# A bound on the index of the expert-row gather in a one-core mixture-of-experts stage

### What does this kernel compute?

```python
def _moe(h, w_router, b_router, w_gate, b_gate, w_up, b_up, w_down, b_down):
    logits = (h @ w_router + b_router).astype(jnp.float32)
    top_val, top_idx = lax.top_k(logits, TOP_K)          # TOP_K = 4 of N_EXP = 32
    top_w = jax.nn.softmax(top_val, axis=-1)
...
    gate = jnp.minimum(xi @ w_gate[e] + b_gate[e], SWIGLU_LIMIT)
    up = jnp.clip(xi @ w_up[e] + b_up[e], -SWIGLU_LIMIT, SWIGLU_LIMIT)
    return ((up + 1.0) * gate * jax.nn.sigmoid(SWIGLU_ALPHA * gate)) @ w_down[e] + b_down[e]
...
    return jax.ops.segment_sum(y[dest] * w_s[:, None], tok_s, num_segments=n_tok)
```

### What was edited?

The gather gets a bound: an index above 559 (`2 * T - 1`) is left out and is no error. To make the empty places fall above it, `rid_i` and `rowf` hold 2r - 1024 in place of 2r, and `hi64` holds 1024 and 1025 in place of 0 and 1. A filled place then has the same index as before, an empty one has 1024 or 1025. `lcol` and `rowf` are both lower by 1024, so the compare for `comb` gives the same. As nothing is written for an empty place any more, DVE zeroes `xg` once before its loop, and POOL waits for that before its iota and the first gather. Later, an empty place holds what an earlier expert left there.

```diff
+NOROW = 1024
...
-            nc.gpsimd.iota(rid_i[:, :], [[2 * P, 3]], 0, 2).then_inc(S["iota3"], 1)
+            nc.gpsimd.iota(rid_i[:, :], [[2 * P, 3]], -NOROW, 2).then_inc(S["iota3"], 1)
...
                 nc.gpsimd.indirect_dma_start(
                     out=xg[:, :], out_offset=None, in_=h_dram.rearrange("r (h n) -> (r h) n", h=2),
-                    in_offset=bass.IndirectOffsetOnAxis(ap=idx[:, 0:1], axis=0)).then_inc(S["xg_in"], 16)
+                    in_offset=bass.IndirectOffsetOnAxis(ap=idx[:, 0:1], axis=0),
+                    bounds_check=2 * T - 1, oob_is_err=False).then_inc(S["xg_in"], 16)
 
             pool.wait_ge(S["h2_stored"], 48)
-            nc.gpsimd.iota(rowi, [[2, T]], 0, 0).then_inc(S["rowi"], 1)
+            pool.wait_ge(S["xg_zero"], 1)
+            nc.gpsimd.iota(rowi, [[2, T]], -NOROW, 0).then_inc(S["rowi"], 1)
             gather(0)
...
             onehot(0, 0)
-            nc.vector.memset(hi64[0:64, :], 0.0).then_inc(S["hi64"], 1)
-            nc.vector.memset(hi64[64:P, :], 1.0).then_inc(S["hi64"], 1)
+            nc.vector.memset(xg[:, :], 0.0).then_inc(S["xg_zero"], 1)
+            nc.vector.memset(hi64[0:64, :], float(NOROW)).then_inc(S["hi64"], 1)
+            nc.vector.memset(hi64[64:P, :], float(NOROW + 1)).then_inc(S["hi64"], 1)
```

### What did one profiled run look like?

One profiled execution on the slowest core, in us unless ns is written; L12 is line 12 of the kernel. 1 busy time (PEld: TensorE's weight loads), 2 busy tenths in 40 slices (PEclk: granted clock), 3 DMA queues, 4 the chain that ended last, 5 costly groups with the idle time before them and its releaser, 6 DMA issues.

```text
span 1463.9 us, 17393 instructions
## 1 busy us (share of the span) xinstructions
PE 1333.3 (91%) x6540; PEld 627.5 (43%) x6540; DVE 540.3 (37%) x1146; ACT 178.4 (12%) x403; POOL 87.6 (6%) x129
## 2 busy tenths in 40 slices
PE   7999999978789599999999899998999899998997
PEld 6775878954374433333333233332333233332332
DVE  2524966737422323333332232332322332322323
ACT  2334113115201000000000000000000000000000
POOL 0000004402200000000000000000000000000000
PEclk9999996988889599999999999999999999999999
DMA  7523974105883895999999999999999999999996
GB/s 238 190 78 119 358 249 147 44 16 163 242 311 144 317 405 227 428 427 427 428 428 425 428 429 426 428 428 427 427 428 427 427 429 427 428 428 428 428 428 271
DMA packets 72923, 488.66 MB, mean 334 GB/s; under 512 B 11065, under 2 KB 15681, under 8 KB 48176
## 3 DMA queue, kind: packets, MB, share of 16 engines
q1 hardware_dynamic: 57576, 450.87, 74.9%
q10 hardware_dynamic: 10032, 20.02, 3.8%
q0 software_dynamic: 5280, 17.31, 3.4%
HBM read 482.35 MB, written 5.92 MB: 334 GB/s over the span
## 4 chain that ended last, share of the span: by engine, by line
DMA 44%; PE 21%; DVE 1%; issue 0%; ACT 0%; DVEq 0%; POOLq 0%; ACTq 0%
DMA wu<-in_w_up 43%; PE bank L1812 18%; PE bank L1822 1%; DMA xg<-h_dram,idx 1%; PE bank L1803 1%; PE bank L1828 1%; PE bank L1862 0%; PE bank L1844 0%; PE bank L1794 0%; DVE u L1965 0%; DVE u L1962 0%; DVE xr L1922 0%; DVE oh L1903 0%; ACT ysb L1892 0%; DVEq L1728 0%
## 5 line engine op out<-in xcount | busy, mean ns | idle before, releaser
L1812 PE MATMUL bank<-wu,xT 128*64 128x512 f32 x992 | 225.2, 598 | 47.3 <-DMA wu<-in_w_up 47.3
L1812 PE MATMUL bank<-wd,hT 128*64 128x512 f32 x1024 | 226.8, 595 | 0.0
L1812 PE MATMUL bank<-wg,xT 128*64 128x512 f32 x992 | 221.2, 599 | 0.0
L502 PE MATMUL bank<-hT,wg 128*128 128x280 f32 x640 | 158.1, 407 | 1.1 <-DVE hT L631 1.1
L1812 PEld LDWEIGHTS bank<-wu,xT 128*64 128x64 f32 x992 | 66.2, 136 | 204.1 <-issue 115.0
L1922 DVE TENSOR_TENSOR xr<-xr,bank 128x512 f32<-128x512 f32 (+1 forms) x198 | 126.2, 677 | 30.8 <-PE bank L1822 27.3
L502 PEld LDWEIGHTS bank<-hT,wg 128*128 128x128 f32 x640 | 123.3, 194 | 31.9 <-DVE hT L631 1.2
L1812 PEld LDWEIGHTS bank<-wd,hT 128*64 128x64 f32 x1024 | 70.7, 137 | 153.9 <-issue 120.8
L1812 PEld LDWEIGHTS bank<-wg,xT 128*64 128x64 f32 x992 | 68.7, 137 | 149.4 <-issue 135.6
L1948 DVE COPY xT<-bank 128x512 f32<-128x512 f32 x32 | 22.1, 691 | 227.4 <-PE bank L1844 227.4
L1822 PE MATMUL bank<-ysb,comb 64*128 64x512 f32 (+1 forms) x384 | 105.3, 626 | 0.8 <-ACT ysb L1892 0.8
(11 more groups left out here) (420 smaller groups left out, 1228.7 us busy)
## 6 DMA issues: line engine op xcount, KB each, us to landing
wd<-in_w_down SPq DMA_DIRECT2D x64, 2048.0 KB, 24.3
wu<-in_w_up SPq DMA_DIRECT2D x62, 2048.0 KB, 26.3
wg<-in_w_gate SPq DMA_DIRECT2D x62, 2048.0 KB, 24.5
wg<-in_w_in ACTq DMA_DIRECT2D x9, 2048.0 KB, 11.2
wd<-in_cache_k SPq DMA_DIRECT2D x64, 256.0 KB, 5.7
wd<-in_cache_v SPq DMA_DIRECT2D x32, 256.0 KB, 3.9
wd<-in_cache_v POOLq DMA_DIRECT2D x32, 256.0 KB, 3.3
wg<-in_w_in SPq DMA_DIRECT2D x2, 2048.0 KB, 12.1
```

The source lines that it names most:

```text
L502: last = mm(ps(b, P, T), w[:, k, P * c:P * c + P], hT[:, k], start=k == 0, stop=k == 7)
L1812: last = mm(bank[b][64 * a:64 * a + 64, :], x[:, k % 4, 64 * (k // 4):64 * (k // 4) + 64], W[buf][:, k, 512 * a:512 * a + 512], start=name ...
```

### What were the times without the change?

| | us |
|---|---|
| median of 3 runs | 1471.04 |
| lowest and highest run | 1468.32, 1473.07 |
| span of the profiled execution (first to last instruction; the page gives no other time of it) | 1463.9 |
| median less span | 7.1 |
| the expert stage within the span, from its first work | 492.8 to the end |

### What happened to the run time?

The kernel now needs 0.57% less time.

Over 7 runs of each kernel the median went from 1468.3 to 1460.2 us: a ratio of 0.9943, 95% interval 0.9919 to 0.9967, or 4.9 to 11.9 us less. The profiled execution of the changed kernel took 1453.8 us and has a span of 1452.1.

A forecast was written before the change was run, and what follows sets the result against it. The kernel was taken as bound by a full DMA stream from about 564.5 us. Terms 0 - 4.7 - 1.0 = -5.7 us took 1471.0 to 1465.3 us, with a range of 1459.8 to 1471.5.

The forecast's parts named there:

- The bound: Whole kernel: the end is when the DMA stream fills, near 564.5 us, plus all the 16 engines carry until 1441.4.
- a DMA share a little under 1.01: Sign in the full stream: lightly loaded engines rest if the busiest sets the pace; 1.01 if all dropped bytes count.
- Part 1: The 30 gathers from 565 us on: empty places are left out, the engine keeping most half rows counts; gain 4.7 us.
- the rival in which all bytes count: Full stream: every dropped byte counts, whichever engine had it; gain 9.0 plus up to 1.5 us, 1460.5 us; chance 0.26.
- that of eight consecutive places: Gathers: each engine has eight consecutive places, so the busiest keeps everything; gain 0.65 and some 0.5 us, 1469.9 us; chance 0.14.
- the one in which nothing is dropped: Gathers: an empty place's index becomes a transfer of the same size that goes nowhere; 1471 us; chance 0.11.
- The term of 4.7 us: Loop gathers, two runs of four places per engine: busiest keeps 182 of 232 half rows; (50 + 8) x 0.081 us.
- the bounds: Limits for the loop gathers' gain: 9.0 us if split evenly, 0.65 us if each engine has eight consecutive places.
- Part 2: First gather, which PE waits for: lands about 1.0 us sooner than 9.50 us, moving the full stream's start one for one.
- The test of the index: First gather: checking each index against the bound was put at taking back 0.8 us of the gain.
- the 1.8 us for fewer packets on the busiest engine: First gather: busiest engine has 4 half rows of 8, taking up to half off some 3.6 us of packets.
- Part 3: Before the first gather: DVE's memset, at most 0.75 us, and POOL's later iota are covered by idle time; cost 0.

The follow-up runs named there:

- the two dealt-out traces: Changed kernel with places dealt one by one over the engines' runs, traced twice; timed at 0.9952 and 0.9927 of the kernel before.
- the packed order: Changed kernel with filled places filling one engine's two runs of four partitions after the other, from engine 0; timed at 0.9981 of the kernel before.
- the bound alone: Kernel before with only the bound added to the gather, empty places still fetched; 945.53 us from the index add to the end of the last wait.
- the first gather alone: Changed kernel with the loop's index held at 559, so only gather 0 leaves rows out; 945.72 us from index add to end of last wait.
- the three traces with whole gathers: Kernel before traced twice, and once with only the bound added; 946.27, 945.78 and 945.53 us from index add to end of last wait.

### Why was the prediction right, point by point?

**The bound.** Right. The stream of loads is full from about 560 us on at 427 GB/s, and dropping bytes that no engine waits for shortened it. The changed kernel's PE lead lasts one turn longer (746.9 us), as it should if the stream falls behind more slowly; but in the two dealt-out traces, which gain more, it ends at 721.6 and 751.7 us, so one trace proves little. One sign did not come: a DMA share a little under 1.01. It is 1.01 in both stretches, and in two digits the difference could not show: the mean engine is relieved of some 53 half rows more than the busiest, about 4 us or 0.5% of the stream.

**Part 1, the split and the busiest engine.** The mechanism was right: turns unchanged from 36 rows on, shorter by 0.32 us up to 32, and the packed order, with the same bytes, at 30.04 us throughout. So the rival in which all bytes count is out for these turns, that of eight consecutive places is out, and q0's bytes put out the one in which nothing is dropped. The term of 4.7 us was mis-sized twice. The price of 0.081 us a half row is 0.074, since a stub of a transfer stays, which makes 4.3. And the loop gave 6.0 and 6.7 us in two traces, some 2 us more than the busiest engine's account, which the prediction has no term for. And this split was chosen because its 4.7 lay midway between the bounds, with no row for it; that it was the right one is in part luck.

**Part 2, the first gather.** 1.0 us expected; it lands 0.9 us sooner on average (8.51 and 8.64, against 9.30 to 9.69 in the three traces with the first gather whole and the loop's too). The size was luck, for both of its terms were off. The test of the index, put at a loss of 0.8 us, costs nothing that shows (9.30 with the bound alone), and the 1.8 us for fewer packets on the busiest engine rest on "3.6 us of packets", which no row gives. Nor is it the busiest engine's packets in the main: packed, that engine keeps all its eight half rows, and the gather still lands after 9.10, 8.81 and 8.56 us, 0.7 sooner on average than whole. What makes it land sooner stays open; in the one trace with the first gather whole and the loop's not, it landed after 10.23. That the gain moves the end one for one was wrong as well: PE's first product, at a clock that rises later, takes part of it back (0.5 of 1.15 us with the first gather alone), and at the end 0.1 us was left in that trace, within the spread.

**Part 3, the memset and the wait.** Right: 0.48 us under 0.94 us of cover, and POOL's iota in time.

**The sum.** 5.7 us forecast; 7.0 us in the stretch from the add to the last wait (945.86 on average in the three traces with whole gathers, 938.88 with the change), and 4.9 to 11.9 us in the timed runs. The right sign and about the right size, but the two misses offset each other in part, one term being too small and one getting partly lost.

**What the forecast missed beside it.** The stage before the experts starts at another time in each execution, 490.9 to 503.3 us at the index add over these traces. That swing is larger than the effect; two single profiles differed by 11.8 us, of which only 7.8 belong to stretches the change can reach.

### What carries over to other kernels?

When a stage is bound by a full stream of transfers, any byte taken out of the stream counts, also from a transfer that nobody waits for; but it counts, in the main, on the engine that keeps most, so ask how the elements of a transfer are dealt to the engines, and deal the real ones out evenly if only some are wanted (2.0 us of the stretch here, which the timed runs could not tell). A change of half a per cent is judged on the stretch that it can touch, not on the span. And a gain ahead of an engine that comes out of a wait at the lower clock may not reach the end in full.

### What was unexpected of the hardware?

- An index beyond the bound does not drop the transfer from the list: 80 packets in each gather with the bound and without, also when all 128 are beyond it, and 0.05 us of stream left for 128 of them. The first gather's landing still fell by 0.9 us.
- The bound itself costs 52 ns of POOL's time for each gather (948 to 1000) and no measurable landing time.
- After its wait for the first gather PE ran at a granted clock of 0.50 and got to 1.00 during the first product, whose length varied from 8.38 to 9.86 us with the moment of that rise.
- Relieving the 16 DMA engines unequally gave 0.9 to 2.5 us more, counted from the end of PE's first product, than the busiest engine's share explains: ahead of expert 13's gather where the places were in runs of four or packed, and spread over the turns where they were dealt out.
